# A hybrid recurrent and attention block on 8 cores: the queries' projection in plain fp32 from the raw weights, and an earlier norm and lower bound for the second tile

**Profiler page.** One profiled execution on the slowest core, in us unless ns is written; L12 is line 12 of the kernel. 1 busy time (PEld: TensorE's weight loads), 2 busy tenths in 40 slices (PEclk: granted clock), 3 DMA queues, 4 the chain that ended last, 5 costly groups with the idle time before them and its releaser, 6 DMA issues.

```text
span 343.3 us, 4348 instructions; the slowest of 8 cores (331.2 to 343.3 us)
## 1 busy us (share of the span) xinstructions
PE 323.6 (94%) x1653; PEld 260.8 (76%) x1653; DVE 255.8 (75%) x340; ACT 212.9 (62%) x285; POOL 27.5 (8%) x44
## 2 busy tenths in 40 slices
PE   4797999999999999999999999999999999999990
PEld 4564657888878788878888885787888888888880
DVE  2698958798985858674626798989976966966864
ACT  1465595777653488657518969628685785775710
POOL 1010007900010001000000020010000000000001
PEclk9999899999999999999999999999888888888886
DMA  7998740447227100034999999997999999999701
GB/s 191 317 336 263 217 179 4 138 177 206 88 100 196 52 1 2 0 124 103 319 294 344 327 292 319 308 303 225 305 319 327 317 326 323 306 327 311 247 0 61
DMA packets 22996, 73.75 MB, mean 215 GB/s; under 512 B 4032, under 2 KB 4288, under 8 KB 22848
## 3 DMA queue, kind: packets, MB, share of 16 engines
q1 hardware_dynamic: 22976, 73.48, 67.8%
HBM read 72.39 MB, written 1.05 MB: 214 GB/s over the span
## 4 chain that ended last, share of the span: by engine, by line
PE 75%; DVE 9%; DMA 6%; ACT 3%; SPq 2%; issue 2%; POOL 1%; POOLq 0%; DVEq 0%; ACTq 0%
PE ps L458 71%; DMA w_raw<-in_weights 6%; DVE w_lo L1131 2%; PE ps L557 2%; PE ps L551 2%; SPq L380 2%; ACT w_hi L854 1%; ACT X L981 1%; DVE xb L1145 1%; POOL rstd L1570 0%; DVE rtmp L1297 0%; DVE xb L1146 0%; DVE stats L1137 0%; DVE res L1500 0%; POOL rstd L1571 0%
## 5 line engine op out<-in xcount | busy, mean ns | idle before, releaser
L1131 DVE TENSOR_TENSOR w_lo<-w_raw,w_hi 128x1024 fp32r<-128x1024 f32 x114 | 133.5, 1225 | 10.9 <-ACT w_hi L854 10.9
L854 ACT ACTIVATE w_hi<-w_raw 128x1024 fp32r<-128x1024 f32 x114 | 112.3, 1050 | 10.9 <-DMA w_raw<-in_weights 10.9
L458 PE MATMUL ps<-w_hi,hT_hi 128*128 128x512 f32 (+2 forms) x280 | 89.2, 403 | 2.9 <-ACT w_hi L854 2.7
L458 PE MATMUL ps<-w_lo,hT_hi 128*128 128x512 f32 (+2 forms) x280 | 86.9, 395 | 2.1 <-DVE w_lo L1131 2.0
L458 PE MATMUL ps<-w_hi,hT_lo 128*128 128x512 f32 (+2 forms) x280 | 86.5, 393 | 0.0
L458 PEld LDWEIGHTS ps<-w_lo,hT_hi 128*128 128x128 f32 (+1 forms) x280 | 51.4, 188 | 16.5 <-DVE w_lo L1131 4.5
L458 PEld LDWEIGHTS ps<-w_hi,hT_hi 128*128 128x128 f32 (+1 forms) x280 | 50.2, 189 | 15.9 <-issue 4.7
L458 PEld LDWEIGHTS ps<-w_hi,hT_lo 128*128 128x128 f32 (+1 forms) x280 | 52.0, 189 | 12.6
L854 ACT ACTIVATE hT_hi<-ps 128x1024 fp32r<-128x1024 f32 (+2 forms) x13 | 10.8, 828 | 26.5 <-PE ps L543 11.1
L458 PE MATMUL ps<-w_hi,uT_hi 128*128 128x512 f32 (+1 forms) x68 | 23.3, 428 | 0.0
L458 PE MATMUL ps<-w_lo,uT_hi 128*128 128x512 f32 (+1 forms) x68 | 22.6, 418 | 0.0
(11 more groups left out here) (212 smaller groups left out, 377.5 us busy)
## 6 DMA issues: line engine op xcount, KB each, us to landing
w_raw<-in_weights SPq DMA_DIRECT2D x118, 512.0 KB, 6.3
xb<-in_x_prior SPq DMA_DIRECT2D x7, 512.0 KB, 7.1
gates<-in_b_gate SPq DMA_DIRECT2D x1, 1024.0 KB, 5.2
rows<-in_ln_g SPq DMA_DIRECT2D x2, 512.0 KB, 7.6
rows<-in_ln_b SPq DMA_DIRECT2D x2, 512.0 KB, 9.5
rows<-in_t_rows SPq DMA_DIRECT2D x1, 576.0 KB, 6.4
xb<-in_x_own SPq DMA_DIRECT2D x2, 256.0 KB, 3.5
rows<-in_t_rows SPq DMA_DIRECT2D x1, 512.0 KB, 9.7
```

The lines of the kernel that those rows point to most:

```text
L458: return nc.tensor.matmul(o, lhsT, rhs, start=start, stop=stop, skip_group_check=True)
L854: return fn(dst, src, ACT.Copy)
L1131: V.tensor_tensor(w_lo[:, s, :], w_raw[:, s, :], w_hi[:, s, :].bitcast(F32), ALU.subtract).then_inc(dve_wlo, 1)
```

**Starting point.**

- time, median of 3 runs (lowest, highest): 346.09 us (344.78, 346.81)
- profiled execution: its own time: 345.42 us
- its span on the slowest core (all cores): 343.3 us (331.2 to 343.3)
- TensorE, VectorE, ScalarE busy: 94%, 75%, 62%
- HBM over the span: 214 GB/s

**Reference program.**

```python
h = layer_norm(jnp.concatenate([meta, x], 1), ln_emb_g, ln_emb_b)
proj = h @ w_in[l]
a_q, a_f, a_i, a_g, b_q, b_k, b_v, g_a, g_b = jnp.split(proj, split_idx, axis=-1)
out_a = hgrn2_branch(a_q, a_f, a_i, a_g, lower_bounds[l], a_norm_g[l])   # gated recurrence, state per head
...
out_b = swa_sink_attention(q, k, v, sink[l].reshape(B_KV_HEADS, B_GROUP))
merged = gates[..., :D_MODEL] * (out_a @ w_proj_a[l]) + gates[..., D_MODEL:] * (out_b @ w_proj_b[l])
h = layer_norm(ALPHA * h + merged @ w_o[l], ln1_g[l], ln1_b[l])
ff = jnp.square(jax.nn.relu(h @ w_up[l])) @ w_down[l]
h = layer_norm(ALPHA * h + ff, ln2_g[l], ln2_b[l])
# in hgrn2_branch
q = jax.nn.silu(q_pre)
f = lb + (1.0 - lb) * jax.nn.sigmoid(f_pre)
k = 1.0 - f
```

**Patch.** The unit `q` is no longer a sum of three fp32r products. ScalarE copies the own transposed tile, unrounded, from PSUM to `hT_raw`, which lies in slot 3 of `w_hi`, and TensorE multiplies it with the raw granules in plain fp32 (`raw_query`). Granules 8 to 11 are added to `RAW`, so neither engine splits them, and the numbers given to `w_high` and `w_low` around them change. On VectorE the norm of tile 1 moves ahead of where those splits stood, the difference of the lower bounds (`lbd`, and `sg` for the row form) moves ahead of `hT_low(1)` and `norm_x(2)`, and `hT_low(2)` and the split of granules 12 and 13 move behind the own gates and `forget(0)`. On ScalarE `w_high(14)` moves behind `hT_high(2)` and `w_high(16)` behind `decays(0)`.

```diff
@@ -132,7 +132,7 @@
 LAST_UNIT = {g: n for n, (_, ids) in enumerate(UNITS) for g in ids}
 
 
-RAW = [g for name in ("pa0", "pa1") for g in UNITS[U[name]][1]]
+RAW = [g for name in ("q", "pa0", "pa1") for g in UNITS[U[name]][1]]
 
 
 def build(nc, x_own, x_ext, x_prior, weights, b_gate, lb_logits, a_norm_g, sink, ln1_g, ln1_b,
@@ -153,7 +153,9 @@
         return t
 
 
+    at_high = base[0]
     w_hi = sb("w_hi", [P, SLOTS, GRAN], F32R)
+    hT_raw = sb("hT_raw", [P, KT, P], at=at_high + 12 * GRAN)
     at_raw = base[0]
     w_raw = sb("w_raw", [P, SLOTS, GRAN])
     w_lo = sb("w_lo", [P, SLOTS, GRAN], F32R, at=at_raw)
@@ -300,6 +302,7 @@
     act_loghi, dve_loglo, dve_tri, pe_R, act_total, pe_total, dve_etot = (sem(n) for n in (
         "act_log_hi", "dve_log_lo", "dve_tri", "pe_running", "act_total", "pe_totalT", "dve_etot"))
 
+    act_raw = sem("act_hT_raw")
     act_k, act_own_k, act_S = sem("act_k"), sem("act_own_k"), sem("act_meta_state")
     act_unit, act_hi, act_lb, act_fs, act_oln, act_E, act_Eq, act_qs, act_ln, act_eD, act_cross = (
         sem(n) for n in ("act_unit", "act_hT_hi", "act_lb", "act_own_sig", "act_own_ln", "act_E", "act_E_q",
@@ -552,6 +555,23 @@
                                            xb[:, i % 3, P * k:P * (k + 1)], ident[:, :])
             last.then_inc(pe_hT, 1)
 
+        def raw_query():
+
+            pe.wait_ge(act_raw, 1)
+            u = U["q"]
+            bank_free(u)
+            ids = UNITS[u][1]
+            for at, g in enumerate(ids):
+                landed(pe, g)
+                for k in range(2):
+                    ins = mm(ps[:, u % 2, :], hT_raw[:, 2 * at + k, :], w_raw[:, slot_of(g), HALF * k:HALF * (k + 1)],
+                             at == k == 0, at == len(ids) - 1 and k == 1)
+                if at < len(ids) - 1:
+                    ins.then_inc(pe_w, 1)
+                if at == 1:
+                    transpose_tokens(1)
+            ins.then_inc(pe_unit, 1)
+
         def transpose4(bank, src, done, rows=P):
             for h in range(HEADS):
                 last = nc.tensor.transpose(ps[0:rows, bank, P * h:P * (h + 1)], src(h), ident[:, :])
@@ -602,7 +622,7 @@
         tokens("own_i", 0)
         act_took(pe, "own_f")
         transpose4(6, lambda h: fpre[:, P * h:P * (h + 1)], pe_fT)
-        tokens("q", 0, after={1: lambda: transpose_tokens(1)})
+        raw_query()
         tokens("ext_f", 1, META)
         transpose_tokens(2)
         act_took(pe, "q")
@@ -918,16 +938,17 @@
             fn(eD[0:rows, :], ps[0:rows, 4, :], ACT.Exp).then_inc(act_eD, 1)
 
         own_high(0)
-        w_high(2)
+        w_high(3)
         own_high(1)
+        w_high(6)
+        act.wait_ge(dve_lo, 1)
+        copy(hT_raw[:, :, :].rearrange("p k n -> p (k n)"), ps[:, 2:4, :].rearrange("p b n -> p (b n)")
+             ).then_inc(act_raw, 1)
         w_high(8)
         taken("own_f", fpre[:, :])
-        w_high(10)
         taken("own_i", pv[:, :])
-        w_high(12)
         hT_high(1)
         taken("q", qpre[:, :])
-        w_high(14)
 
         act.wait_ge(dve_lbd, 1)
         fn(lb[:, :], lbd[:, :], ACT.Sigmoid)
@@ -940,10 +961,10 @@
         act.wait_ge(act_lb, 1)
         forget(0)
         hT_high(2)
+        w_high(14)
         act.wait_ge(pe_qT, 1)
         fn(qsig[:, :], ps[:, 7, :], ACT.Sigmoid).then_inc(act_qs, 1)
         log_tables()
-        w_high(16)
         act.wait_ge(dve_of, 1)
         own_f = fst[:, :, :].rearrange("p h n -> p (h n)")
         fn(pin[:, 2, :], own_f, ACT.Ln).then_inc(act_oln, 1)
@@ -955,6 +976,7 @@
         fn(decay[:, :], heads4(pin[:, 2, :])[:, :, CHUNK - 1], ACT.Exp).then_inc(act_Eq, 1)
         values(0)
         decays(0)
+        w_high(16)
         forget(1)
 
         def keys_and_values(t, name):
@@ -1227,25 +1249,21 @@
         own_low(0)
         w_low(1)
         own_norm(1)
-        w_low(2)
+        w_low(3)
         own_low(1)
         w_low(6)
         stats_x(1)
-        w_low(9)
+        w_low(8)
         norm_x(1)
-        w_low(12)
         stats_x(2)
-        hT_low(1)
-        norm_x(2)
 
         dve.wait_ge(small_in, 32)
         dve.wait_ge(lbrow_in, 32)
         V.tensor_tensor(lbd[:, :], lbl[:, 0, :], lbl[:, 1, :], ALU.subtract)
         mark(V.tensor_scalar(negsink[:, :], sinks[:, :], -1.0, None, ALU.mult))
         V.tensor_tensor(sg[:, :], lbrow[:, :], omlrow[:, :], ALU.subtract).then_inc(dve_lbd, 1)
-        w_low(13)
-        hT_low(2)
-        w_low(14)
+        hT_low(1)
+        norm_x(2)
         dve.wait_ge(dve_ones, 1)
         dve.wait_ge(pe_hT0, 1)
         mark(V.memset(scanmask[:, 0:HALF - CHUNK + 1:CHUNK], 0.0))
@@ -1259,6 +1277,8 @@
         settle()
         V.tensor_scalar(fst[:, :, :], fst[:, :, :], TINY, None, ALU.max).then_inc(dve_of, 1)
         forget(0)
+        hT_low(2)
+        w_low(14)
         dve.wait_ge(act_oln, 1)
         V.tensor_tensor_scan(pin[:, 2, :], scanmask[:, :], pin[:, 2, :], 0.0, ALU.mult, ALU.add).then_inc(dve_scan, 1)
         dve.wait_ge(act_qs, 1)
```

**Outcome.** The kernel needs nearly the same time, 0.34% more.

The changed kernel takes 346.03 us (median of 22 runs), the kernel before 345.01 us (22 runs); the ratio is 1.0034, with a 95% interval of 1.0019 to 1.0050. It is slower, by a third of a per cent. The profiled execution took 345.75 us, with a span of 343.6 us on the slowest core and 341.0 to 343.6 on all. The experiments ran on two other chips, where the kernel before takes about 336 us. Some executions had cores at a lower granted clock: the ratios leave these out, and beside the ratios the spans of single cores at a clock above 0.975 are compared, as a mean with its standard error, which stands alone for three runs with few undisturbed executions.

A forecast was written before the change was run, and what follows sets the result against it. The prediction took the kernel, where the change acts, as bound by the preparation of weights, not by TensorE; 3.0 - 0.8 - 0.6 = 1.6 us gained gave 344.4 us, range 342.6 to 346.6.

The forecast's parts named there:

- the late low part: Second tile's gates: VectorE takes both lower-bound rows first, so the low part ends near 37.6 us, about 0.8 us late.
- 3.0 us gained in the queries' unit: Queries' unit, from 28.3 us: it ends near 36.2 us instead of 39.15, 3.0 us sooner.
- 0.6 lost further on: Near 94.98 us, VectorE's own chain, with ScalarE's moved copies ahead of the first prior tile's gates, takes back 0.6 us.
- The price of the plain fp32 matmuls: Queries' unit: eight plain fp32 matmuls replace 24 fp32r ones, at 0.86 us each, 6.9 us for eight.
- its other side: 55 to 95 us: ScalarE's and VectorE's chain unmoved or a microsecond later, and a new wait lowers the clock: 347.9 us.
- the chance of 0.41: Whole kernel: time within 0.5% of the kernel before, chance 0.41, against 0.46 for faster and 0.13 for slower.
- a shift near 95 us passes to the end: Behind VectorE's wait at 94.98 us: the remaining 1.6 us should reach the end, TensorE being at nine tenths from there.

The follow-up runs named there:

- second comparison: The changed kernel run again, nothing altered, beside the plain fp32 queries alone: ratio 1.0038 to the kernel before, single cores 333.51 us against 332.74.

**Why the prediction was wrong.**

A gain of 1.7 us was forecast, to 344.4 us; the kernel became slower by 0.34% (1.2 us). The measured 346.03 us is inside the stated range of 342.6 to 346.6, but on the other side of the kernel before. The main cause is that ScalarE's copies of granules 14 and 15 (two blocks of weights) were moved in front of the sigmoid that empties the first prior tile's PSUM bank; TensorE waits 1.47 us for that bank on all eight cores. The second tile's low part, which now waits for a row that lands late, costs about as much (1.3 us) and varies by core. The two together are more than the 1.3 us that the plain fp32 queries do save. With the copies alone put back the kernel was level with the one before (ratio 1.0006, 0.9989 to 1.0023): the late low part by itself uses up the gain, and the copies turn it into a loss.

The forecast took three terms, together 1.6 us faster: 3.0 us gained in the queries' unit, 0.8 lost by the late low part, 0.6 lost further on. The runs have 1.7, 1.3 and 1.6, together 1.2 us slower.

- **The price of the plain fp32 matmuls was right.** It was put at 0.86 us each, 6.9 us for eight. After the change eight records (four matmuls) fill 3.43 us up to the transposes, and the whole unit takes 7.34 us on the mean of the cores, transposes included, with no wait. The Trainium skill, in "FP8 and Floating Point Precision", section "TensorE Precision Notes", has true fp32 as four passes through the array; the trace comes near it, with 0.86 us against 0.23 us for an fp32r matmul of the same shape, a factor of 3.7.
- **The gain of the queries' unit was sized too large.** It was put at 3.0 us, from the slowest core of one execution, where the unit took 10.65 us. On the mean of the eight cores it took 9.0 us before and 7.34 after: 1.7 us. In that unit TensorE waited 1.6 to 2.0 us for a low half on all eight cores, but only cores 0 and 4 of that execution had a lower granted clock behind the wait (0.79 between 32 and 40 us), and there the unit took 10.65 and 10.24 us, against 8.3 to 9.0 on the others; core 1 waited 2.01 us and kept a clock of 1.00. A consequence seen on two cores of eight was priced as if all had it. In size this is the largest miss, 1.3 us; by itself it would have left a gain of 0.3 us.
- **The late low part was foreseen, but it varies by core.** It was put at 0.8 us. The mean wait is 0.6 us in the changed kernel's trace, and it is 0 to 1.53 us by core; with the copies put back it was once 3.12 us, with the clock at 0.65 over the 4 us behind it. It hangs on when the last lower-bound row lands. The metric is the slowest core, so the cores with a late row count. With the low part put back in front and the copies put back too, cores took 331.3 us; with the copies alone put back, 332.6 us: the late low part costs 1.3 us (errors 0.26 and 0.21). In the changed kernel itself it may be less: with the low part alone put back, cores were 0.2 us above the kernel before, against 0.8 for the changed kernel, with an error of 0.5 in the difference.
- **The step whose mechanism was wrong is what was given back further on.** It was put at 0.6 us, as VectorE's chain near 95 us, with the moved copies named only as a burden on it. VectorE's chain takes about 0.4 us (of 1.7 gained up to the second tile's gates, 1.3 reach the end where the copies and the low part are put back). The copies' price was paid elsewhere, and directly by TensorE: 1.2 us. The rows of the kernel before were enough to find it, on core 1: from TensorE's small matmul at 56.28 us ScalarE runs an exponential (0.59), a table load (1.28) and the sigmoid, which ends at 59.84, while TensorE has 3.0 us of the own tile's key and value unit and starts the next at 60.20. The sigmoid's end is 0.36 us ahead of the unit's start, and after the change it comes 1.90 us later, counted from that small matmul (56.54 to 62.00 against 56.28 to 59.84). The unit starts 1.6 us later so counted (62.10 against 60.20), and the trace shows 1.47 us of it as idle. Since that chain starts from TensorE itself, no gain ahead of it helps: the wait is 1.47 us on every core, with the plain queries and, where the copies alone are moved, without them.
- **That the late copies would cost a microsecond was in the prediction as its other side**, as a delay of ScalarE's and VectorE's chain between 55 and 95 us, at 347.9 us with a drop of the clock. The price was near; it came as a wait of TensorE for the bank and not through that chain, and the clock's part did not come (1.00 from 40 to 80 us). The outcome fell to the chance of 0.41 for a time within 0.5%, on the slower side of it.
- **That a shift near 95 us passes to the end was right.** With the copies moved in the kernel before and nothing else, cores took 333.7 us instead of 332.5 (errors 0.33 and 0.12): of the 1.47 us, 1.2 reached the end. Before, TensorE had waited for VectorE near 95 us by 0.2 to 1.0 us on six of the eight cores; with the copies moved it doesn't wait there, so the new wait took the place of that one.

The sum, by runs of single parts, on single cores: plain queries alone 1.3 us faster (ratio 0.9961, 0.9935 to 0.9987); the moved copies cost 1.2 us (error 0.35), tried in the kernel before; the late low part costs 1.3 us (error 0.3) on top. Together this makes 1.2 us slower, with an error of about 0.5. The change as a whole measured 1.2 and 1.3 us on the slowest core (1.0034, and 1.0038 in a second comparison), but only 0.8 (error 0.2) on single cores in the second. This agrees within the errors; that one of the waits hides a part of the other isn't excluded.

The Trainium skill, in "PSUM — Partial Sum Buffer", section "PSUM bank collisions raise a hardware error", asks that PSUM be guarded with semaphores by bank (and quadrant), not by address. The kernel does that with two banks in turn, and the trace shows what it costs when the reader is late: TensorE stands for 1.47 us, and the unit starts 0.10 us behind the sigmoid's end. The collision itself is in no run here.

Open: whether the copies behind the sigmoid, with the low part in front, would keep the gain on all cores. It wasn't tried.

**What to carry to other kernels.**

When work moves on an engine that is off the critical path, list the PSUM banks and buffers that the engine empties behind the new place, and for each the slack until the matrix engine wants it; here it was 0.36 us for 2.0 us of copies. Size a gain from all cores of the profile and not from the slowest, as a wait's aftermath (a lower clock) may be on a few of them only. And don't put a wait for a late-issued load ahead of work on which a nearer consumer depends: its landing time varies by core, and the slowest core is the time.

**What the runs showed of the hardware that was not expected.**

- The same wait had different clocks behind it. TensorE's clock has two levels, 1.2 and 2.4 GHz, and the rows give the mean of a stretch as a share of the higher one. In the kernel before, core 0 waited 1.99 us and its granted clock between 32 and 40 us was 0.79; core 1 waited 2.01 us and had 1.00 (windows of core 0 and of core 1; the granted clock is the third number from the end):

```profile
32.00:40.00 8.00, 6.68 (x26) 5.20 (x27) 7.90 (x10) 2.11 (x4) 0.74 (x2) 0.79 0.87 261
...
32.00:40.00 8.00, 6.03 (x30) 4.11 (x31) 7.90 (x10) 2.31 (x3) 0.74 (x2) 1.00 0.79 228
```

- A switch of ScalarE's table cost 1.31 us between the exponential's end and the sigmoid's start (57.93 to 59.24 in the kernel before, core 1), of which the load is 1.28. The Trainium skill, in "ScalarE: Activation LUTs", section "What ACT_TABLE_LOAD costs", has about 1.28 us for the load, as here, and a drain of 1.38 us besides; in this trace no such drain shows, so the measured 1.31 us is what a switch costs in this kernel.
- A load of 4 KB held the issuing queue for 10.6 to 11.9 us on the cores of the kernel before and for 10.1 to 11.9 after, and the two rows of 256 KB behind it were issued only then. Why it was held isn't shown.
